# Expert loop of a one-core layer kernel: the gather product for the next job moved behind both halves of the down product

### Which function is being tuned?

```python
def moe_ffn(h, w_router, b_router, w_gate_up, b_gate_up, w_down, b_down):
    ht = h.reshape(B * T, D)
    logits = (ht @ w_router) + b_router
    top_val, top_idx = lax.top_k(logits, TOP_K)
    top_w = jax.nn.softmax(top_val, axis=-1)
    combine = jnp.sum(jax.nn.one_hot(top_idx, N_EXPERTS) * top_w[..., None], axis=1)
    for e in range(N_EXPERTS):
        gu = ht @ w_gate_up[e] + b_gate_up[e]            # 1024 -> 2048
        gate = jnp.minimum(gu[:, :D_EXPERT], SWIGLU_LIMIT)
        up = jnp.clip(gu[:, D_EXPERT:], -SWIGLU_LIMIT, SWIGLU_LIMIT)
        act = (up + 1.0) * (gate * jax.nn.sigmoid(SWIGLU_ALPHA * gate))
        y = y + combine[:, e:e + 1] * (act @ w_down[e] + b_down[e])
    return y.reshape(B, T, D)
```

### What was edited?

The call of `gather(j + 1)`, with the wait that goes with it in the first job, stands behind the second half of the down product (`q == 1`) and no longer behind the first.

```diff
                                 ins.then_inc(spent[slot_of(p, 8 + 2 * q + a)], 1)
                             elif k == KF - 1 and b == 0 and a == 1:
                                 ins.then_inc(j_D, 1)
-                    if q == 0 and not last:
+                    if q == 1 and not last:
                         if first:
                             evacuated("cnt")
                         gather(j + 1)
```

### Where does the old version spend its time?

One profiled execution on the slowest core, in us unless ns is written; L12 is line 12 of the kernel. 1 busy time (PEld: TensorE's weight loads), 2 busy tenths in 40 slices (PEclk: granted clock), 3 DMA queues, 4 the chain that ended last, 5 costly groups with the idle time before them and its releaser, 6 DMA issues.

```text
span 1280.6 us, 13865 instructions
## 1 busy us (share of the span) xinstructions
PE 1213.1 (95%) x5738; PEld 591.6 (46%) x5738; DVE 344.4 (27%) x669; ACT 158.1 (12%) x296; POOL 41.9 (3%) x73
## 2 busy tenths in 40 slices
PE   8999999999999999999999999899999989999988
PEld 7687896468444343343333334343423333343422
DVE  2747653402232113121130312020211303031202
ACT  3353320014111000010000000000100000000001
POOL 4100220000000000000000000000000000000000
PEclk9999999999999999999999999999999999999999
DMA  8634410382889999999999999999999999999995
GB/s 256 230 119 140 137 67 1 95 311 102 358 336 427 429 426 428 428 426 429 427 426 427 428 427 428 428 426 428 429 426 427 429 426 429 427 427 429 427 420 236
DMA packets 58396, 445.74 MB, mean 348 GB/s; under 512 B 12664, under 2 KB 12696, under 8 KB 32600
## 3 DMA queue, kind: packets, MB, share of 16 engines
q1 hardware_dynamic: 55288, 444.69, 84.1%
q10 hardware_dynamic: 3040, 0.08, 0.1%
HBM read 443.69 MB, written 1.07 MB: 347 GB/s over the span
## 4 chain that ended last, share of the span: by engine, by line
PE 62%; DMA 33%; SPq 2%; DVE 1%; issue 1%; ACT 1%; POOL 0%; DVEq 0%; POOLq 0%; ACTq 0%
DMA ring<-in_w_down_dram 21%; PE ps L2089 17%; PE ps L2040 11%; PE ps L1472 9%; DMA kvx<-in_w_down_dram 6%; DMA work<-in_w_down_dram 6%; PE ps L1977 4%; PE ps L1479 4%; PE ps L1706 2%; PE ps L1779 2%; SPq L493 2%; PE ps L1984 1%; PE ps L1560 1%; PE ps L2052 1%; PE ps L1677 1%
## 5 line engine op out<-in xcount | busy, mean ns | idle before, releaser
L2040 PE MATMUL ps<-ring,work 128*64 128x512 f32 x1248 | 279.0, 601 | 18.4 <-DMA ring<-in_w_gate_up_dram 18.2
L2040 PEld LDWEIGHTS ps<-ring,work 128*64 128x64 f32 x1248 | 92.4, 138 | 201.1 <-issue 194.7
L1389 DVE TENSOR_TENSOR xs<-xs,ps 128x512 f32<-128x512 f32 x64 | 44.0, 688 | 400.2 <-PE ps L1984 400.2
L2089 PE MATMUL ps<-ring,work 128*64 128x512 f32 x608 | 136.8, 597 | 6.7 <-DMA ring<-in_w_down_dram 5.1
L2040 PE MATMUL ps<-early,work 128*64 128x512 f32 x208 | 95.1, 612 | 9.0 <-DMA kvx<-in_w_gate_up_dram 9.0
L2040 PE MATMUL ps<-kvx,work 128*64 128x512 f32 x208 | 95.2, 613 | 0.0
L2040 PE MATMUL ps<-rowsT,work 128*64 128x512 f32 x192 | 86.4, 604 | 9.0 <-DMA work<-in_w_gate_up_dram 9.0
L938 ACT ACTIVATE work<-ps 128x512 f32<-128x512 f32 x32 | 19.1, 597 | 569.6 <-DVE ps L1402 569.6
L1472 PE MATMUL ps<-rowsT,ring 128*128 128x256 f32 x384 | 84.4, 380 | 3.2 <-DVE rowsT L1006 3.2
L2040 PE MATMUL ps<-work 128*64 128x512 f32 x192 | 86.6, 605 | 0.0
L2089 PEld LDWEIGHTS ps<-ring,work 128*64 128x64 f32 x608 | 42.6, 137 | 81.3 <-issue 73.6
(11 more groups left out here) (314 smaller groups left out, 1208.9 us busy)
## 6 DMA issues: line engine op xcount, KB each, us to landing
ring<-in_w_gate_up_dram SPq DMA_DIRECT2D x74, 2048.0 KB, 36.7
ring<-in_w_down_dram SPq DMA_DIRECT2D x34, 2048.0 KB, 36.4
early<-in_w_gate_up_dram SPq DMA_DIRECT2D x12, 2048.0 KB, 35.4
kvx<-in_w_gate_up_dram SPq DMA_DIRECT2D x12, 2048.0 KB, 39.7
rowsT<-in_w_gate_up_dram SPq DMA_DIRECT2D x12, 2048.0 KB, 35.4
work<-in_w_gate_up_dram SPq DMA_DIRECT2D x12, 2048.0 KB, 39.7
ring<-in_w_in_dram SPq DMA_DIRECT2D x7, 2048.0 KB, 9.9
work<-in_w_down_dram SPq DMA_DIRECT2D x6, 2048.0 KB, 38.5
```

Source lines behind the costliest of these rows:

```text
L1389: V.tensor_tensor(dst, dst, ps[banks[tb]][:, :], ALU.add).then_inc(j_add, 1)
L2040: ins = M.matmul(ps[b][r, :], hgT[:, k, r], w[a][:, kk, WIDE * b:WIDE * b + WIDE], start=False, stop=(k == KD - 1))
L2089: ins = M.matmul(ps[4 + b][r, :], actT[:, k, r], w[a][:, kk, WIDE * b:WIDE * b + WIDE], start=False, stop=(k == KF - 1))
```

### How fast was the old version?

| what | before |
|---|---|
| time, median of 3 runs | 1282.23 us |
| the profiled execution's own time, its span | 1282.27 us, 1280.6 us |
| mean granted TensorE clock | 0.992 |
| TensorE matmul busy | 1213.1 us (95%) |
| VectorE busy | 344.4 us (27%) |
| read from HBM | 443.69 MB |
| data rate in the 40 slices from the 14th (about 416 us) to the last but one | 426 to 429 GB/s, one of 420 |
| gather product of one job (L1977) | 3.77 us |
| one half of the down product (L2089) | 7.0 us |
| VectorE L1367, one bank of gathered rows | 0.69 us each |
| start of the down product in jobs 1 to 4 | 449.83, 503.50, 557.10, 610.70 us |
| the same in jobs 5 to 8 | 668.02, 726.76, 785.38, 845.74 us |

### Faster or slower?

About level: a run takes 0.39% more time than it did.

The changed kernel takes 1286.51 us (median of 6 runs, 1284.88 to 1287.87) against 1281.55 us before (6 runs, 1281.02 to 1282.59): a ratio of 1.0039, 95% interval 1.0027 to 1.0051, so about 5 us slower. Its profiled execution is one of its shorter ones: its own time is 1285.54 us, its span 1283.8 us, 3.2 us above the span before.

The account below looks back on a forecast made before the run. The prediction took weight transfers to bound the kernel where the change acts; the last job's later start, less its waits, left up to 0.4 us: 1282.2 + 0.4 = 1282.6 us, range 1281.5 to 1284.2.

Parts of the forecast that it names:

- The transfers bound the loop, and their rate doesn't change.: Loop: DMA engines stay full, a job's 25.2 MB taking 58.8 us against TensorE's 53.6 us; the change leaves the bytes unaltered.
- One exposed wait of about 0.9 us per job for the gathered rows, paid from TensorE's slack.: Before the next job's biases: the second bank of rows, formerly hidden, is exposed, paid from 5.2 us slack per job.
- The DMA queue of the first jobs doesn't run empty.: Jobs 1 to 5: the queue, 13.0 us deep at its thinnest, waits longer than all these delays together.
- The slower end that was named for an empty queue, 1286.7 us: Jobs 1 to 5: later buffers empty the DMA queue, costing about 5 x 0.9 us; slower by over 0.2% got chance 0.05.
- The second down half would wait 1.9 us for data.: Second down half: its data lands at 1209.5, so TensorE would idle 1.9 us where it gathered before.
- The last job starts 1.9 us later, because the branch's 3.0 us cover the VectorE work.: Last job's biases: they start about 1.9 us later, at 1223.4, with the VectorE work hidden under the branch's 3.0 us.
- 0.3 to 0.4 us of this reach the end.: Last job: waits of 0.99 us (second quarter) and 0.57 us (last data) absorb the later start except 0.3 to 0.4 us.

### Why was the prediction wrong?

The changed kernel takes 1286.5 us, 5 us more than before. The main cause is the branch into the last job, ahead of which the short matmuls of the gather now stand last. With the gather moved in the job ahead of that branch alone the kernel took 1286.36 us; with the gather moved in all other jobs it took 1281.55 us, against 1281.55 to 1281.88 us unchanged. In the traces, TensorE's idle time at that branch grew from 3.04 to 5.45 us, and its clock was at the lower level behind it.

- **The transfers bound the loop, and their rate doesn't change.** Right. 428 GB/s from 400 to 1200 us before and after, and the kernel with all but one gather moved is as fast as before.
- **One exposed wait of about 0.9 us per job for the gathered rows, paid from TensorE's slack.** Right: 0.86 us ahead of the biases in jobs 2 and 3, and with fourteen of the fifteen gathers moved nothing of it reached the end. Ahead of the last job it hides in the idle time at the branch: 5.38 and 5.45 us with this wait, 5.30 us without it.
- **The DMA queue of the first jobs doesn't run empty.** Right: its shortest time from issue to landing fell from 13.0 to 12.7 us only. The slower end that was named for an empty queue, 1286.7 us, lies close to the measured time by coincidence; what it describes didn't happen.
- **The second down half would wait 1.9 us for data.** Right: 1.87 us.
- **The last job starts 1.9 us later, because the branch's 3.0 us cover the VectorE work.** This is the step that failed. The branch does cover that work, but the step took its idle time for a constant. Sixteen products of 128 columns put ahead of the branch, with no engine to wait for, made it 5.30 us; eight of 512 columns made it 0.67 us. This fits an idle time that is what a longer time of the branch leaves once the array has worked off what was already handed to it. So the start slipped by 3.8 us (1221.45 to 1225.25): 1.4 us from the wait and the gather, 2.4 us from the branch.
- **0.3 to 0.4 us of this reach the end.** Wrong in size, for the reason above and for a term that the sum left out: the clock. The eight bias products took 2.09 instead of 1.14 us, and from the biases to the scatter the lower clock cost 1.5 us against the run with the idle time of 0.67 us.

In the profiled executions the sum is: start 3.8 us later; 1.5 us for the clock; 1.2 us gained where the wait for the second quarter falls away (0.99 us with TensorE's restart: 16.17 us from the biases to the scatter before, 14.95 us without a wait or a slow clock); so 4.1 us later at the first down half. 0.8 us are gained where the last wait for data (0.57 us) falls away, so 3.3 us remain at the last scatter (1273.66 to 1276.93), and 3.2 us in the span. The two waits thus take up 2.0 us in all. By this sum a start 1.9 us later alone would have cost nothing; the 2.4 us of the branch and the 1.5 us of the clock are what reached the end.

These 3.3 us are less than the 5 us between the medians, in part because the profiled execution of the changed kernel was already 0.56 us ahead when the down product ahead of the branch began, while that of the kernel before, at 1282.27 us, is 0.7 us above its median. Counted from the start of that down product, the last scatter starts after 73.94 us in the kernel before (1199.72 to 1273.66), 77.77 us in the changed kernel (1199.16 to 1276.93) and 78.79 us with the gather moved ahead of the branch alone (1198.46 to 1277.25): 3.8 and 4.9 us more. The two differ by how long the lower clock lasted: 16.42 and 17.50 us from the biases to the scatter.

How far the sequencer runs ahead of the array can be estimated from two of the idle times. The second down half takes 7.02 us for 32 matmul instructions, 0.219 us each; the additional short ones 3.77 us for 32, 0.118 us each. A lead of N matmul instructions that explains 5.30 - 3.04 = 2.26 us is 2.26 / 0.101 = 22, and the branch, with the read of its flag, then takes 22 x 0.219 + 3.04 = 7.9 us in all. The eight long products give the array 16 instructions of 0.441 us, and six of the down product are ahead of them: 8.4 us, more than 7.9 us. All of it should be hidden by this, and 0.67 us were left. This is an estimate from three points, two of them to fit it, and supposes that the branch itself takes equally long in each.

The Trainium skill, in TensorE: Matmul & The Clock Gate, in the table that opens it, gives TensorE a queue of 64 instructions. The estimate is of the same order: 22 matmuls and their weight loads are some 44 instructions. The Trainium skill, in Runtime: NRT & Kernel Launch, section "Instruction fetch mechanics", says that a taken branch whose target isn't in the fetch window forces a DMA fetch "before execution can continue"; no run here shows whether that is what the 7.9 us consist of.

What stays open: whether the length of the lower clock alone makes the spread of 3 us between executions of the changed kernel wasn't shown, as only one of its executions has a trace. Why the clock was at its lower level behind 2.94 us of idle time in one kernel and not behind 3.04 us in the kernel before wasn't settled either; so it isn't shown that the longer idle time alone brought it down.

### What carries over to other kernels?

The idle time at a branch need not be the branch's whole price; here it was what the array's backlog left of it. Put long instructions last ahead of a loop's edge or an If, and short ones (128 columns, transposes) further up. Where transfers set the pace of a loop, a small wait per turn can cost nothing, as it did here, but the last turn has no later transfer to hide behind: sum it up by itself, wait by wait. And where an idle time of TensorE grows, price the products behind it at the lower clock too.

### What did the runs show of the hardware?

- At the If into the last job, with the read of its flag, TensorE's idle time depended on the width of the matmuls ahead of it: 3.04 us behind 32 instructions of 7.02 us in all, 5.30 us behind 32 of 3.77 us, 0.67 us behind 16 of 7.06 us. At the end of the loop's body it was 1.97 to 1.99 us with half of the down product last and 4.36 to 4.58 us with the gather last.
- Behind 5.30 to 5.45 us of idle time the same eight bias products took 2.09 us and not 1.14 us in each of the three profiles that have it. Behind about 3 us they took 2.09 us in one profile (2.94 us idle) and 1.14 us in another (3.04 us idle).
